# Two of the four expert planes of each token tile added in by accumulating transfers of GpSimd's queue

## The chip, the cores and the metric

The kernel runs on one core of a Trainium2 chip (trn2). The metric is device time in microseconds (us); lower is better. The core has TensorE (PE in the profile), VectorE (DVE), ScalarE (ACT), GpSimd (POOL) and SyncE (SP), and 16 DMA engines that serve the queues of all of them.

## The reference

One layer of an encoder on 512 tokens of 1024 numbers: RMS norm, an input projection, a retention part and a pooling part, an output projection added to x; then a mixture of 32 experts, of which each token takes four; then a last RMS norm. The end is what matters here:

```
x = x + concat(ret, pool) @ w_out
x = x + moe(rms_norm(x), ...)      # sum over the token's 4 experts of gate * expert(token)
y = rms_norm(x, norm_final_w)
```

All inputs and outputs are float32. Each expert has a 1024 x 2048 and a 1024 x 1024 weight matrix, 12 MB together, and every expert is evaluated.

## The kernel before, in words

**Tiles.** The 512 tokens are four tiles (`NT` = 4, `t` = 0 to 3) of 128 tokens, one on each partition. The residual x after the mixer is kept in DRAM as `x_kept`. Each expert e works on up to 88 rows (`CAP`), which are gathered by a matmul with a 0/1 matrix.

**The stream of weights.** SyncE loads every expert's weights in 12 chunks of 1 MB (`chunk`, `place`, L610 and L596) into 12 raw slots. ScalarE makes the high half of the float16 split (`act_high`, L421), VectorE the low half (`dve_low`, L424), and TensorE multiplies (`product`, L445; `pe_down`, L480). A slot is loaded anew when VectorE's count `low_ready` says that it has been split. The instructions of each engine are in an order written out by hand (`stage` in each block).

**The planes.** Results of experts 0 to 29 are scattered as rows to DRAM by indirect DMAs of GpSimd (`pool_scatter`, L506). The tensor `planes` has 4 x 512 rows: plane k holds for each token the scaled output of its k-th choice. Rows of the last two experts aren't scattered. They are added by TensorE from `y_kept` and `y_last` with matrices of gates.

**The ending.** It is the function `rest` in each engine's block, reached through `ending` (L538).

- SyncE (L695): loads `x_kept` into `total[:, t, :]` for the four tiles (L698, 512 KB each, `kept_loaded[t]`), then for i = 0 to 7 loads `pair(i)` (L704, 1 MB each, `pair_loaded[i]`): two planes of tile t = i // 2, planes 0 and 1 for even i, planes 2 and 3 for odd i. A pair goes where a raw slot was, so each waits for `low_ready`. Then it stores each tile when `out_ready` says that it is done (L707).
- VectorE (L1861): `add_planes(t)` waits for the tile's loads and adds three planes into `total[:, t, :]`, one instruction each (L1866, L1867, L1869), every one waited for (`step`). `add_last(t)` (L1871) adds what TensorE has in PSUM, after `bias_done` t + 1. `finish(t)` (L1876) does the last norm: four small instructions on the sum of squares that ScalarE made (`inverse_root`, L1483; ScalarE's L1120), and one product with the norm's weight (L1880). The order by hand is below.
- TensorE (L1439): for each tile products with the two last experts' rows (`kept`, `last`), then `plane(t)`, which waits for `pair_loaded[2 * t + 1]` and adds plane 3 by a product with the identity (all L1442, as they go through `add`).
- GpSimd (L787): nothing. Its last work is the scatter of expert 29.

```
add_planes(0)
add_planes(1)
add_last(0)
add_planes(2)
finish(0)
add_last(1)
add_planes(3)
finish(1)
add_last(2)
finish(2)
add_last(3)
finish(3)
```

Of the kernel before, what the change touches and what calls it, by code (L numbers as in the profile page):

```python
# [26 lines left out]
ALU = mybir.AluOpType  # L27
# [8 lines left out]
P = 128  # L36
# [16 lines left out]
def build_program(nc, x, norm_mix_w, w_in, ret_norm_w, w_pool, pool_scale, w_out, norm_ffn_w, w_router,  # L53
                  b_router, w_gu, b_gu, w_down, b_down, norm_final_w, rope, decay, small, zeros, out):
    _, S, D = x.shape
    E = w_router.shape[2]
    F = w_down.shape[2]
    NT = S // P
# [22 lines left out]
    planes = nc.dram_tensor("planes", [ROWS_K, D], F32, kind="Internal").ap()  # L81
    nothing = nc.dram_tensor("nothing", [1, P], F32, kind="Internal").ap()

    with ExitStack() as ctx:
# [3 lines left out]
        def sem(name):  # L88
            return ctx.enter_context(nc.semaphore(name))
# [242 lines left out]
        kept_loaded = [sem(f"kept_loaded{t}") for t in range(NT)]  # L332
        pair_loaded = [sem(f"pair_loaded{i}") for i in range(2 * NT)]
        scattered = sem("scattered")
# [45 lines left out]
        total = reg_vg[:, 0:4096].rearrange("p (t d) -> p t d", t=NT)  # L380

        def pair(i):
            return raw(raw_slot(E // 2, 0, DN_CH + i) if i < 6 else i - 6).rearrange("p (k d) -> p k d", k=2)
# [7 lines left out]
        def raw_slot(h, q, c):  # L391
            if isinstance(h, int) and nth(2 * h + q, c) < RAW:
                return phase(c)
            return TURN[(c - DN_CH - RAW) % SLOTS]
# [6 lines left out]
        def raw(slot):  # L401
            if slot < RAW:
                return ring[:, slot, :]
            return (x_sb[:, 0:2].rearrange("p t d -> p (t d)"), x_sb[:, 2:4].rearrange("p t d -> p (t d)"),
                    extra[:, :], reg_vg[:, 4096:4096 + SLOT], reg_d, reg_r)[slot - RAW]
# [158 lines left out]
        def _(sp):  # L564
# [130 lines left out]
            def rest():  # L695
                sp.wait_ge(gathered, 2 * E)
                for t in range(NT):
                    sp.dma_start(total[:, t, :], x_kept[t * P:(t + 1) * P, :]).then_inc(kept_loaded[t], 16)  # L698
                sp.wait_ge(scattered, 16 * (E - 2))
                for i in range(2 * NT):  # L700
                    t, k = i // 2, 2 * (i % 2)
                    sp.wait_ge(low_ready, nth(E, DN_CH + i) - SLOTS + 1 if i < 6 else nth(E, i - 6) + 1)
                    src = planes.rearrange("(k t p) d -> t p k d", k=TOP_K, t=NT)[t, :, k:k + 2, :]
                    sp.dma_start(pair(i), src).then_inc(pair_loaded[i], 16)  # L704
                for t in range(NT):
                    sp.wait_ge(out_ready, t + 1)
                    sp.dma_start(out_d[:, t, :], total[:, t, :]).then_inc(out_stored, 16)  # L707
                sp.wait_ge(out_stored, 16 * NT)
# [4 lines left out]
        @block.gpsimd  # L713
        def _(pool):
            pool.memset(ones[:, :], 1.0).then_inc(consts_made, 1)
            pool.memset(pT[:, :, 0:PADS], 0.0).then_inc(pad_ready, 1)

            pool.wait_ge(win_high, 4)
            pool.tensor_tensor(win_half(win_split(1)[:, 1], 1), win_half(win(1), 1), win_half(win_split(1)[:, 0], 1),
                               ALU.subtract).then_inc(win_pool_low, 1)  # L720

            pool.wait_ge(rw_loaded, 16)
            for t in range(NT):
                pool.wait_ge(silu_ready, t + 1)
                pool.tensor_tensor(gate_sb[:, t, :], gate_sb[:, t, :], rw_sb, ALU.mult).then_inc(gate_ready, 1)

            step = 0
            pool.wait_ge(pad_ready, 1)
            for n, g in enumerate(reversed(range(H))):
                emptied(pool, ("z", 16 + n))  # L730
                src = pT[:, g, :]
                if n:
                    pool.wait_ge(pooled_ready, n)
                w = 1
                while w < WINDOWS[g]:
                    dst = psum_a if src is not psum_a else psum_b

                    pool.tensor_tensor(dst[:, w:PADS + S], src[:, w:PADS + S], src[:, 0:PADS + S - w], ALU.add)\
                        .then_inc(pool_step, 1)
                    pool.memset(dst[:, 0:w], 0.0).then_inc(pool_step, 1)  # L740
                    step += 2
                    pool.wait_ge(pool_step, step)
                    src = dst
                    w *= 2

                pool.tensor_tensor(src[:, PADS:2 * PADS], src[:, PADS:2 * PADS], corr[:, g, :], ALU.mult)\
                    .then_inc(window_ready, 1)


            pool.wait_ge(small_loaded, 16)  # L750
            pool.wait_ge(window_ready, H)
            pool.tensor_copy(slot_row[64:SCAT, :], no_row[64:SCAT, :].to_broadcast([SCAT - 64, E]))\
                .then_inc(spare_placed, 1)
            pool.tensor_copy(more_row[64:SCAT, :], no_row[64:SCAT, :]).then_inc(spare_placed, 1)
            pool.wait_ge(bgu_loaded, 32)
            pool.tensor_scalar(bgu_raw[:, F:2 * F], bgu_raw[:, F:2 * F], 1.0, None, ALU.add).then_inc(bgu_shifted, 1)
            pool.wait_ge(zeroed, 16 * TOP_K)

            def add_rows(e):
                if e:  # L760
                    pool.wait_ge(scattered, 16 * e)
                pool.wait_ge(row_ready, 2 * e + 2)
                pool_scatter(pool, slot_row[0:SCAT, e:e + 1]).then_inc(scattered, 16)

            for e in range(E - 2):
                add_rows(e)

            most = most_slots(pool)

            def last_added():  # L770
                pool.wait_ge(scattered, 16 * (E - 2))

            def one(e, b, n):
                pool.wait_ge(more["meta"], n)
                pool.tensor_tensor(pool_pad[0:64, :], no_row[0:64, :], no_row[0:64, :], ALU.add)                    .then_inc(more["pad"], 1)
                pool.wait_ge(zeroed, 16 * TOP_K)
                pool.wait_ge(more["pad"], n)
                pool.wait_ge(more["row"], n)
                pool_scatter(pool, more_row[0:SCAT, 0:1]).then_inc(more["stored"], 16)
                pool.wait_ge(more["stored"], 16 * n)  # L780

            def skip(n):
                pool.sem_inc(more["pad"], 1)
                pool.dma_start(nothing, small[0:1, 0:P]).then_inc(more["stored"], 16)
                pool.wait_ge(more["stored"], 16 * n)

            def rest():  # L787
                pool.nop()

            ending(pool, most, rest, one, skip, last_added)  # L790


# [682 lines left out]
        def _(dve):  # L1475
            steps = [0]

            def step(ins):
                ins.then_inc(dve_step, 1)
                steps[0] += 1  # L1480
                dve.wait_ge(dve_step, steps[0])
# [379 lines left out]
            def rest():  # L1861
                steps[0] = done
                def add_planes(t):
                    dve.wait_ge(kept_loaded[t], 16)
                    dve.wait_ge(pair_loaded[2 * t], 16)
                    step(dve.tensor_tensor(total[:, t, :], total[:, t, :], pair(2 * t)[:, 0, :], ALU.add))  # L1866
                    step(dve.tensor_tensor(total[:, t, :], total[:, t, :], pair(2 * t)[:, 1, :], ALU.add))  # L1867
                    dve.wait_ge(pair_loaded[2 * t + 1], 16)
                    step(dve.tensor_tensor(total[:, t, :], total[:, t, :], pair(2 * t + 1)[:, 0, :], ALU.add))  # L1869

                def add_last(t):  # L1871
                    dve.wait_ge(bias_done, t + 1)
                    xs = total[:, t, :].rearrange("p (b c) -> p b c", b=2)
                    dve.tensor_tensor(xs, ps[:, 2 * t:2 * t + 2, :], xs, ALU.add).then_inc(acc_ready, 1)

                def finish(t):  # L1876
                    inverse_root(12 + t, 1, D)
                    if t == 0:
                        dve.wait_ge(fin_loaded, 16)
                    dve.scalar_tensor_tensor(total[:, t, :], total[:, t, :], rstd[:, 12 + t, 0:1], fin_w,  # L1880
                                             ALU.mult, ALU.mult).then_inc(out_ready, 1)
# [13 lines that stand above are left out]
# [65 lines left out]
```

## Time and profile before

| | |
|---|---|
| time, median of 3 runs | 1230.32 us (1228.8 to 1230.8) |
| time of the profiled execution | 1229.5 us |
| its span | 1227.7 us |
| PE / DVE / ACT / POOL busy | 94% / 90% / 77% / 7% |
| from DRAM read / written | 443.26 MB / 24.38 MB |
| mean rate of the DMA engines | 373 GB/s |

The span runs from the first to the last instruction of one profiled execution; 1.8 us of its time lie around it. Starts are in us from the span's start. In a row of the timeline the first number is the start and the second how long it took (of x2 and more, from the first start to the last end); in brackets stands how long the engine had been idle before and what ended that. A row of an engine's queue ("SPq", "POOLq") is the issue of a transfer, not the transfer. An issue's row in the DMA view gives the size and the us from the issue's start to landing.

### The profile page before, as it was taken

Reading aid. Unit: us, or ns where it says so; the run is one execution under the profiler, and the core shown is the slowest. Engines: PE = TensorE matmul, PEld = TensorE weight load, DVE = VectorE, ACT = ScalarE, POOL = GpSimd, SP = SyncE. Lnnn points to the kernel's source line nnn. Section 1 sums busy time; section 2 is a strip of 40 time slices with the busy share of each in tenths; the row PEclk is TensorE's granted clock in tenths of the full one; section 3 lists DMA queues with packets and bytes.
Section 4 is the critical chain, followed back from the end, with each engine's and each line's share of the span. In section 5 each row is a group of like instructions: output and inputs, shape, how many; then the busy total and the mean of one; then the engine's idle time right before and its main releaser. Section 6 shows DMA issues by size and latency. Waiting matters only on the chain.

```text
span 1227.7 us, 40078 instructions
## 1 busy us (share of the span) xinstructions
PE 1150.9 (94%) x17576; PEld 890.1 (73%) x17577; DVE 1107.3 (90%) x804; ACT 939.4 (77%) x825; POOL 88.2 (7%) x69
## 2 busy tenths in 40 slices
PE   5999999899999999999999999899999999998995
PEld 3454655888888888887777878777787877787862
DVE  5856576999999999999999999999999999999987
ACT  4434345889888888888888888888888888888861
POOL 0110400010000000000000000000000000000000
PEclk9999999999999999999999999999999999999998
DMA  9605774999999999999999999999999999999993
GB/s 347 229 10 206 273 276 162 396 406 420 421 420 420 420 420 421 420 421 419 421 421 419 420 419 420 417 420 419 418 420 415 418 408 420 410 420 407 419 355 122
DMA packets 73143, 457.80 MB, mean 373 GB/s; under 512 B 10034, under 2 KB 10546, under 8 KB 23520
## 3 DMA queue, kind: packets, MB, share of 16 engines
q1 hardware_dynamic: 68480, 445.30, 88.8%
q0 software_dynamic: 3360, 7.93, 1.7%
q8 instruction: 140, 2.29, 0.8%
q10 hardware_dynamic: 1152, 2.19, 0.6%
q14 instruction: 11, 0.09, 0.0%
HBM read 443.26 MB, written 24.38 MB: 381 GB/s over the span
## 4 chain that ended last, share of the span: by engine, by line
DMA 38%; DVE 25%; PE 22%; issue 10%; ACT 4%; DVEq 0%; SPq 0%; ACTq 0%
DMA ring<-in_w_gu_dram 37%; DVE ring L425 18%; PE ps L1156 8%; PE ps L448 5%; ACT ring L422 3%; PE ps L485 3%; PE ps L1259 2%; PE ps L441 1%; DVE arena L529 1%; DVE arena L523 1%; DVE arena L519 1%; PE ps L1196 1%; DMA ring<-in_w_in_dram 1%; PE ps L1442 1%; PE ps L1184 1%
## 5 line engine op out<-in xcount | busy, mean ns | idle before, releaser
L448 PE MATMUL ps<-arena,ring 128*128 128x88 f16 x12288 | 515.2, 206 | 4.7 <-issue 4.0
L448 PEld LDWEIGHTS ps<-arena,ring 128*128 128x128 f16 x12288 | 501.3, 101 | 19.6 <-issue 5.4
L425 DVE SCALAR_TENSOR_TENSOR ring<-ring 128x2048 f16<-128x2048 f32 x196 | 444.4, 2285 | 22.1 <-ACT ring L422 21.7
L422 ACT ACTIVATE ring<-ring 128x2048 f16<-128x2048 f32 x196 | 372.6, 1910 | 89.5 <-DMA ring<-in_w_gu_dram 50.4
L485 PE MATMUL ps<-ring,arena 128*88 128x512 f16 x1536 | 352.8, 380 | 2.9 <-DVE arena L529 2.3
L425 DVE SCALAR_TENSOR_TENSOR ring<-arena,ring 128x2048 f16<-128x2048 f32 x156 | 348.9, 2284 | 2.4 <-ACT ring L422 2.0
L422 ACT ACTIVATE ring<-arena 128x2048 f16<-128x2048 f32 x156 | 293.2, 1906 | 23.9 <-DMA arena<-in_w_down_dram 11.5
L485 PEld LDWEIGHTS ps<-ring,arena 128*88 128x88 f16 x1536 | 175.2, 121 | 126.2 <-DVE arena L529 2.6
L507 POOL DMA_INDIRECT planes<-arena,slot_row x30 | 62.4, 2081 | 929.1 <-ACT arena L532 900.1
L441 PEld LDWEIGHTS ps<-arena 128*128 128x128 f16 x2048 | 85.6, 100 | 8.5 <-issue 2.1
L441 PE MATMUL ps<-arena 128*128 128x88 f16 x2048 | 90.6, 205 | 1.2 <-issue 1.0
L1156 PE MATMUL ps<-ring,arena 128*128 128x512 f16 x384 | 87.7, 387 | 3.2 <-DVEq L1504 3.2
L425 DVE SCALAR_TENSOR_TENSOR ring<-extra,ring 128x2048 f16<-128x2048 f32 x32 | 73.2, 2286 | 1.5 <-ACT ring L422 1.1
L1156 PEld LDWEIGHTS ps<-ring,arena 128*128 128x128 f16 x384 | 37.9, 99 | 47.4 <-DVEq L1504 3.6
L422 ACT ACTIVATE ring<-extra 128x2048 f16<-128x2048 f32 x32 | 61.1, 1909 | 4.6 <-PE ps L448 3.4
L470 PE MATMUL ps<-own,late 128*128 128x88 f16 x512 | 27.7, 209 | 36.9 <-DVE arena L519 32.5
L470 PEld LDWEIGHTS ps<-own,late 128*128 128x128 f16 x512 | 23.5, 101 | 50.0 <-DVE arena L519 46.6
L497 ACT ACTIVATE arena<-ps 128x704 f16<-128x704 f32 x64 | 47.3, 739 | 1.3 <-PE ps L441 1.3
L1259 PE MATMUL ps<-ring,arena 128*128 128x512 f16 x192 | 42.4, 379 | 0.2 <-issue 0.2
L532 ACT ACTIVATE arena<-ps,slot_gate 88x512 f32<-88x512 f32 x60 | 37.2, 669 | 0.0
L1259 PEld LDWEIGHTS ps<-ring,arena 128*128 128x128 f16 x192 | 18.7, 99 | 22.3 <-issue 1.0
L526 ACT ACTIVATE arena<-arena 128x704 f16<-128x704 f32 x32 | 25.0, 781 | 11.1 <-DVE arena L523 11.1
(171 smaller groups left out, 610.2 us busy)
## 6 DMA issues: line engine op xcount, KB each, us to landing
ring<-in_w_gu_dram SPq DMA_DIRECT2D x130, 1024.0 KB, 25.7
arena<-in_w_gu_dram SPq DMA_DIRECT2D x94, 1024.0 KB, 24.4
ring<-in_w_down_dram SPq DMA_DIRECT2D x66, 1024.0 KB, 24.6
arena<-in_w_down_dram SPq DMA_DIRECT2D x62, 1024.0 KB, 24.8
extra<-in_w_gu_dram SPq DMA_DIRECT2D x32, 1024.0 KB, 25.9
ring<-in_w_in_dram SPq DMA_DIRECT2D x4, 2048.0 KB, 13.1
ring<-in_w_out_dram SPq DMA_DIRECT2D x2, 2048.0 KB, 8.5
arena<-planes SPq DMA_DIRECT2D x4, 1024.0 KB, 22.3
```

The costliest lines, as they stand in the source:

```text
L422: return act.activation(split_of(slot)[:, 0, :], raw(r), ACT.Copy, scale=SCALE_W)
L425: return dve.scalar_tensor_tensor(split_of(slot)[:, 1, :], raw(r), SCALE_W, split_of(slot)[:, 0, :], ALU.mult, ALU.subtract)
L441: mm = pe.matmul(o, parts[:, i, t, d * P:(d + 1) * P], onehot[:, t, :], start=(t == 0), stop=(t == NT - 1), skip_group_check=True)
L448: mm = pe.matmul(o, w[:, i, cols], src[:, j, k, :], start=start and n == 0, stop=stop and n == 2, skip_group_check=True)
L470: pe.matmul(GU[:, b, j * CAP:(j + 1) * CAP], bgu_parts[:, gu_cols(b, j)], own[:, bass.ds(e, 1)].to_broadcast([P, CAP]), start=(j == 0), st ...
L485: mm = pe.matmul(rows[:, half, :], acts[:, j, f, :], w[:, i, col:col + 512], start=f == 0 and n == 0, stop=f == KD - 1 and n == 2, skip_gr ...
L497: return act.activation(xT[:, q, i].rearrange("p (a k) c -> p a (k c)", a=2), src, ACT.Copy)
L507: return pool.indirect_dma_start(out=planes, out_offset=bass.IndirectOffsetOnAxis(ap=rows, axis=0), in_=y_row[0:SCAT, :], in_offset=None, ...
L526: return act.activation(act_parts(0, acts), gub[:, 1], ACT.Copy, scale=ACT_SCALE)
L532: return act.activation(rows[0:CAP, half * 512:(half + 1) * 512], out_of[:, half, :], ACT.Copy, scale=scale)
L1156: mm = pe.matmul(bank(("z", n)), lhsT, rhs, start=(k == 0 and step == 0), stop=(k == KD - 1 and step == 2))
L1259: mm = pe.matmul(bank(("out", m)), mixT[:, i, k, t * P:(t + 1) * P], w[:, j, col:col + 512], start=(n == 0 and step == 0), stop=(n == KD - ...
```

## The change

SyncE loads only the odd pairs (planes 2 and 3). Planes 0 and 1 of each tile are added into `total[:, t, :]` in SBUF by eight DMAs of GpSimd's queue with `accum_op=ALU.add`, 512 KB each: plane 0 of tiles 0 to 3, each after its `kept_loaded[t]`, then plane 1 of tiles 0 to 3, each after the landing of the tile's first. Both count on `pair_loaded[2 * t]`. VectorE's `add_planes` waits for 32 there and keeps one sum, that of plane 2.

```diff
@@ SyncE, rest @@
                 sp.wait_ge(scattered, 16 * (E - 2))
-                for i in range(2 * NT):
-                    t, k = i // 2, 2 * (i % 2)
+                for i in range(1, 2 * NT, 2):
+                    t, k = i // 2, 2
                     sp.wait_ge(low_ready, nth(E, DN_CH + i) - SLOTS + 1 if i < 6 else nth(E, i - 6) + 1)
@@ GpSimd, rest @@
-                pool.nop()
+                pool.wait_ge(scattered, 16 * (E - 2))
+                for k in range(2):
+                    for t in range(NT):
+                        if k == 0:
+                            pool.wait_ge(kept_loaded[t], 16)
+                        else:
+                            pool.wait_ge(pair_loaded[2 * t], 16)
+                        row = (k * NT + t) * P
+                        pool.dma_start(total[:, t, :], planes[row:row + P, :], accum_op=ALU.add)\
+                            .then_inc(pair_loaded[2 * t], 16)
+                for t in range(NT):
+                    pool.wait_ge(pair_loaded[2 * t], 32)
@@ VectorE, rest, add_planes @@
-                    dve.wait_ge(kept_loaded[t], 16)
-                    dve.wait_ge(pair_loaded[2 * t], 16)
-                    step(dve.tensor_tensor(total[:, t, :], total[:, t, :], pair(2 * t)[:, 0, :], ALU.add))
-                    step(dve.tensor_tensor(total[:, t, :], total[:, t, :], pair(2 * t)[:, 1, :], ALU.add))
+                    dve.wait_ge(pair_loaded[2 * t], 32)
                     dve.wait_ge(pair_loaded[2 * t + 1], 16)
                     step(dve.tensor_tensor(total[:, t, :], total[:, t, :], pair(2 * t + 1)[:, 0, :], ALU.add))
```

## Rows read from the trace of the kernel before

**Rows 1.** The page's slices: 40 equal parts of the span, busy tenths.
```profile
DVE  5856576999999999999999999999999999999987
...
DMA  9605774999999999999999999999999999999993
```

**Rows 2.** The timeline of the ending, VectorE: last split, first and last sums.
```profile
1183.54 4.49 DVE L425 SCALAR_TENSOR_TENSOR ring<-ring 128x2048 f16<-128x2048 f32 x2 [0.70 <-ACT ring L422]
1189.70 1.23 DVE L1866 TENSOR_TENSOR arena<-arena 128x1024 f32<-128x1024 f32 x1 [1.66 <-DMA arena<-planes]
...
1200.43 1.22 DVE L1874 TENSOR_TENSOR arena<-ps,arena 128x1024 f32<-128x1024 f32 x1 [1.91 <-PE ps L1442]
1201.57 1.21 DVE L1866 TENSOR_TENSOR arena<-arena,ring 128x1024 f32<-128x1024 f32 x1
...
1204.08 1.23 DVE L1869 TENSOR_TENSOR arena<-arena,ring 128x1024 f32<-128x1024 f32 x1
```

**Rows 3.** The same timeline, VectorE from tile 1's last sum to the end.
```profile
1207.51 1.22 DVE L1874 TENSOR_TENSOR arena<-ps,arena 128x1024 f32<-128x1024 f32 x1
...
1212.42 0.15 DVE L1487 TENSOR_SCALAR var<-ss 128x1 f32<-128x1 f32 x1
...
1214.59 1.22 DVE L1874 TENSOR_TENSOR arena<-ps,arena 128x1024 f32<-128x1024 f32 x1
...
1217.02 0.15 DVE L1487 TENSOR_SCALAR var<-ss 128x1 f32<-128x1 f32 x1 [1.21 <-ACT ring L1120]
...
1219.40 1.22 DVE L1874 TENSOR_TENSOR arena<-ps,arena 128x1024 f32<-128x1024 f32 x1
...
1223.00 1.28 DVE L1880 SCALAR_TENSOR_TENSOR arena<-arena,rstd 128x1024 f32<-128x1024 f32 x1
```

**Rows 4.** The timeline, TensorE: last weights, plane 3 of tiles 0 and 3.
```profile
1182.90 10.56 PE L485 MATMUL ps<-ring,arena 128*88 128x512 f16 x48 [2.31 <-DVE arena L529]
...
1198.44 1.88 PE L1442 MATMUL ps<-arena,sm 128*128 128x512 f32 x4
...
1212.18 1.88 PE L1442 MATMUL ps<-ring,sm 128*128 128x512 f32 x4
```

**Rows 5.** SyncE's queue, single issues: last weights, first and last kept tile.
```profile
1155.91 0.33 SPq L416 DMA_DIRECT2D ring<-in_w_down_dram  x1
1157.20 0.33 SPq L698 DMA_DIRECT2D arena<-x_kept  x1
1164.11 2.12 SPq L698 DMA_DIRECT2D arena<-x_kept  x1
```

**Rows 6.** DMA view of these three issues: KB, us to landing.
```profile
ring<-in_w_down_dram SPq DMA_DIRECT2D x1, 1024.0 KB, 26.1
arena<-x_kept SPq DMA_DIRECT2D x1, 512.0 KB, 26.1
arena<-x_kept SPq DMA_DIRECT2D x1, 512.0 KB, 22.9
```

**Rows 7.** First and last of eight pair loads: issue, then landing.
```profile
1166.92 1.46 SPq L704 DMA_DIRECT2D arena<-planes  x1
arena<-planes SPq DMA_DIRECT2D x1, 1024.0 KB, 22.7
...
1189.13 2.31 SPq L704 DMA_DIRECT2D ring<-planes  x1
ring<-planes SPq DMA_DIRECT2D x1, 1024.0 KB, 18.0
```

**Rows 8.** Stretches: length, engines' busy us (instructions), PEclk, DMA share, GB/s.
```profile
1182.00:1196.00 14.00, 13.10 (x55) 7.15 (x56) 10.23 (x8) 6.68 (x8) 0.00 (x0) 1.00 1.02 395
1196.00:1206.00 10.00, 10.00 (x25) 4.43 (x24) 7.81 (x10) 1.59 (x4) 0.00 (x0) 1.00 0.49 200
```

**Rows 9.** The scatter's line: GpSimd's durations min/median/max in ns, then landing.
```profile
L507 POOL DMA_INDIRECT planes<-arena,slot_row x30: 911/2460/3090, 270.3 to 1157.1; - x30
...
DMA to landing us min/median/max: 7.8/9.8/10.5
```

## The prediction

> **What bounds the kernel now.** I read the page's slices first. VectorE and the DMA engines stand at 9 tenths nearly from slice 8 on, and both fall off only in the last two slices [rows 1]. So the stream of weights is limited by transfers and splitting together, and the change doesn't touch it: all its edits lie in the ending. The timeline of the ending comes next. VectorE does the last split of weights until 1188.0, then waits 1.66 us for the first planes, adds, and at 1200.43 starts tile 0's last sum after a wait for TensorE [rows 2]. From there it hardly stops: three sums until 1205.3 [rows 2], the norm of tile 0, tile 1's last sum at 1207.51, and so on to 1224.3 [rows 3]; the store of tile 3 fills the rest of the 1227.7. TensorE does the last weights from 1182.90, then 16 products of the ending, and is through with tile 3 at 1212.18 + 1.88 = 1214.06, 5.3 us before VectorE takes it up at 1219.40 [rows 3, 4]. So from 1200.4 on VectorE's sums set the end, and behind them, 5.3 us lower, TensorE.
>
> Third, the transfers under it. SyncE's queue is long: the last weights, issued at 1155.91, land 26.1 us later, at 1182.0; the first kept tile at 1157.20 + 26.1 = 1183.3, the last at 1164.11 + 22.9 = 1187.0 [rows 5, 6]. The eight pairs land from 1166.92 + 22.7 = 1189.6 to 1189.13 + 18.0 = 1207.1 [rows 7]: seven steps in 17.5 us, 2.5 us for 1 MB. In the stretch to 1196 the engines are all busy, and from 1196 to 1206 half of them (share 0.49) while pairs keep landing at the same pace [rows 8]. So some engines have emptied their part by 1196 and the others decide when a transfer lands, and on these there is no gap between 1183 and 1207.
>
> **VectorE's arithmetic.** Call A0 to A3 the starts of L1874 for the four tiles; before, they are 1200.43, 1207.51, 1214.59 and 1219.40. Where no sum of planes is between (tile 2 to 3) the step is 4.81 us: ScalarE's squares are in by 2.43 us, the norm takes the rest [rows 3]. With one sum left (1.23) after L1874 (1.22) the sum ends within these 2.43, so each step becomes 4.81. Otherwise, if tile t's planes are ready at R(t), the sum (1.23) and the norm (from L1487 at 1212.42 to L1874 at 1214.59, 2.17 [rows 3]) give the next start at R(t) + 3.45. So:
>
> - A0 = the later of 1200.43 and R(1) + 1.3
> - A1 = the later of A0 + 4.81 and R(2) + 3.45
> - A2 = the later of A1 + 4.81 and R(3) + 3.45
> - A3 = A2 + 4.81, and not before TensorE's 1214.06
>
> Where A3 moves, the end moves with it.
>
> **What is removed.** Eight sums, L1866 and L1867 for each tile, 8 x 1.23 = 9.8 us of VectorE. Four lie before 1200.43, where it waits for transfers and TensorE, and are worth nothing. Four lie behind: 4.9 us by their own time. By the steps, A3 could be 1200.43 + 3 x 4.81 = 1214.86 in place of 1219.40: 4.5 us less, and 0.8 above TensorE's bound. Also removed are four issues of SyncE, whose queue is only waiting; nothing.
>
> **What is added.** Eight transfers of 512 KB on GpSimd's queue. None can be issued ahead of the first kept tile at 1183.3, after the last weights (1182.0), so the stream of weights and TensorE's last 48 products are not delayed. GpSimd has nothing else to do, so its waits hold up nobody but its own later issues, and its wait at the end costs nothing as VectorE ends later. But these transfers take turns with SyncE's on the same DMA engines, which have no gap then [rows 8].
>
> The price of an accumulating transfer isn't in the trace. From below: as a plain one, 1.25 us for 512 KB (half of 2.5). It must however fetch the target as well as the addend, so 1 MB is read for 512 KB added. At the rate of the pair loads that is 2.5 us [rows 7]. From above: if reading one, reading the other and writing back came one after another, 3.75 us. I take 2.5: the nearest row is one that reads 1 MB.
>
> The Trainium skill (Collectives: The Full Stack, "The bandwidth ceiling: the fold count and why AG ≠ RS ≠ AR") says that a transfer with a sum is slower not for the sum but since it needs two source reads, and gives a measured ratio of 1.93; by that ratio, as an estimate, the eight would take 19.3 us of the engines' time in place of my 20. No run here shows it yet; it speaks against this change.
>
> **The sum.** Of the pairs' 8 MB half are taken from SyncE's queue (10.0 us less), and the accumulating transfers bring 8 x 2.5 = 20.0. The last landing moves from 1207.1 to 1217.1, and it is R(3), since plane 1 of tile 3 is last in GpSimd's queue. With the queues taking turns, the landings of GpSimd's are 2.5 + 1.25 = 3.75 us apart: R(2) = 1213.35, R(1) = 1209.6. The first round's four fill the queue for some 15 us, so the second round's waits for the first cost no gap. Then A0 = 1210.9, A1 = the later of 1215.7 and 1216.8 = 1216.8, A2 = 1221.6, A3 = 1226.4, which is 7.0 us later than 1219.40. SyncE's odd pairs would land 7.5 us apart, the last with R(3) at 1217.1, and TensorE would end at 1219.0, under A3. So 1229.5 + 7.0 = 1236.5 for the profiled execution. The median of the runs stands 0.8 above the profiled one, so 1237.3.
>
> GpSimd must also issue. Its scatter, the nearest row, took 0.91 to 3.09 us, median 2.46 [rows 9], with VectorE splitting beside it. The Trainium skill (SBUF — State Buffer, "SBUF: two separate sides") has VectorE and GpSimd share a port pair by an exclusive lock, which can keep GpSimd from writing descriptors. By the row's lowest price eight issues are 7.3 us, by its highest 24.7. Against 30 us of transfers (10 of SyncE, 20 of its own) both are hidden, so the sum stays.
>
> **The rivals.**
>
> *The transfers are hidden, and VectorE's sums are really saved.* This needs R(1) by 1199.1, R(2) by 1201.8 and R(3) by 1206.6; then A3 = 1214.86 and the median 1225.8. It decides at R(1): above 1203.7 (A3 = R(1) + 15.7) the kernel is no longer faster. For it: GpSimd's transfers are short, and half of the DMA engines are idle from 1196 on [rows 8]. Against it: by first come the first round alone goes ahead of any tile's second, and a pair with two planes of tile 0, which landed at 1189.6, becomes two rounds over all tiles. Chance 0.11.
>
> *The plain price.* The last landing stays at 1207.1, 2.5 us apart: R(1) = 1202.1, R(2) = 1204.6. Then A0 = 1203.4, A1 = 1208.2, A2 = 1213.0, A3 = 1217.8: 1.6 us less, 1228.7. If instead each issue takes 2.46 us and lands 9.8 us from its start, as the scatter [rows 9], tile 1's second starts at 1183.4 + 5 x 2.46 = 1195.7 and lands at 1205.5: A3 = 1221.2, 1.8 us more, 1232.1. So no difference that can be told. For it: the scatter's rows don't look dear. Against it: two reads. Chance 0.18.
>
> *Triple price.* The last landing is 1227.1, 5 us apart: R(1) = 1217.1, R(2) = 1222.1. A0 = 1218.4, A1 = 1225.6, A2 = 1230.5, A3 = 1235.3: 15.9 more, 1246.2. Chance 0.14.
>
> *One at a time.* If each of the eight takes the scatter's whole 9.8 us [rows 9] with nothing beside it, R(3) = 1183.4 + 78.4 = 1261.8 and A3 = R(3) + 8.3 = 1270.1: 50.7 more, 1281. Against it: they wait for each other only within a tile. Chance 0.04.
>
> **How the numbers follow.** The doubled price has the remaining 0.53. A measurement of this kernel can tell about 0.2% (2.5 us) from no change. Faster by more: the first rival and a little of the plain price, 0.12. Within: the rest of the plain price, 0.16. Slower: 0.72. The range leaves out the first rival and one at a time and takes in the plain price at its lower end and the triple price at its upper: 1227.0 to 1247.5.
>
> **What would show it.** In the profile after: the last second-round landing near 1217 and the queue of GpSimd with 4 MB and more than twice the share of a plain 4 MB; VectorE idle before its one sum of tile 1 until about 1209.6, with a DMA of GpSimd as the one that ended it; L1874 near 1210.9, 1216.8, 1221.6, 1226.4; L1866 and L1867's sums gone; the weights' landings and L485's start at 1182.9 unmoved. Wrong is the forecast if R(3) is by 1211 (A3 at or under 1219.4 by that term), if VectorE waits for SyncE's odd pairs or TensorE in place of GpSimd's transfers, or if a split of weights moves.

## The result

The changed kernel takes 1239.2 us (median of 4 runs, 1237.07 to 1239.47) against 1230.1 before (the median with a fourth run): a ratio of 1.0068, interval 1.0056 to 1.0081, so 6.9 to 10.0 us slower. The forecast was 1237.3. The profiled execution took 1239.47 us with a span of 1237.2.

The ending of the changed kernel, VectorE. Lines have moved: the sum of plane 2 is L1877 (was L1869), the tile's last sum L1882 (was L1874), the norm's first instruction L1498 (was L1487), its product L1888 (was L1880).

```profile
1185.79 4.50 DVE L425 SCALAR_TENSOR_TENSOR ring<-ring 128x2048 f16<-128x2048 f32 x2 [0.70 <-ACT ring L422]
1210.17 1.23 DVE L1877 TENSOR_TENSOR arena<-arena 128x1024 f32<-128x1024 f32 x1 [19.88 <-DMA arena<-planes]
1212.81 1.23 DVE L1877 TENSOR_TENSOR arena<-arena 128x1024 f32<-128x1024 f32 x1 [1.42 <-DMA arena<-planes]
1214.07 1.22 DVE L1882 TENSOR_TENSOR arena<-ps,arena 128x1024 f32<-128x1024 f32 x1
1215.90 1.22 DVE L1877 TENSOR_TENSOR arena<-arena,ring 128x1024 f32<-128x1024 f32 x1 [0.60 <-DMA arena<-planes]
...
1219.33 1.22 DVE L1882 TENSOR_TENSOR arena<-ps,arena 128x1024 f32<-128x1024 f32 x1
...
1224.14 1.22 DVE L1882 TENSOR_TENSOR arena<-ps,arena 128x1024 f32<-128x1024 f32 x1
...
1228.94 1.22 DVE L1882 TENSOR_TENSOR arena<-ps,arena 128x1024 f32<-128x1024 f32 x1
```

In place of 1.66 us [rows 2], VectorE waits 19.88 us for the first tile, then 1.42 and 0.60 for the next two, each time for an accumulating transfer. Tile 0's last sum starts at 1214.07 in place of 1200.43 [rows 2]. From there the steps are 5.26, 4.81 and 4.80 us, where they had been 7.08, 7.08 and 4.81 [rows 2, 3]: the saved sums give back 4.1 us (18.97 to 14.87), but they do so from a start that is 13.6 us later.

GpSimd's own instructions are the issues of its transfers (L796). This is its timeline:

```profile
1184.20 1.91 POOL L796 DMA_DIRECT2D arena<-planes  x2 [22.52 <-DMA arena<-x_kept]
1186.36 0.86 POOL L796 DMA_DIRECT2D arena<-planes  x1 [0.25 <-DMA arena<-x_kept]
1187.62 0.87 POOL L796 DMA_DIRECT2D arena<-planes  x1 [0.40 <-DMA arena<-x_kept]
1194.04 0.86 POOL L796 DMA_DIRECT2D arena<-planes  x1 [5.55 <-DMA arena<-planes]
1198.98 0.86 POOL L796 DMA_DIRECT2D arena<-planes  x1 [4.07 <-DMA arena<-planes]
1203.01 0.86 POOL L796 DMA_DIRECT2D arena<-planes  x1 [3.17 <-DMA arena<-planes]
1206.78 0.86 POOL L796 DMA_DIRECT2D arena<-planes  x1 [2.91 <-DMA arena<-planes]
```

Each row of the second round starts when the first on its tile has landed: 4.9, 4.0 and 3.8 us apart. The last of them needs 11.6 us to land, by the DMA view of that one issue:

```profile
arena<-planes POOLq DMA_DIRECT2D x1, 512.0 KB, 11.6
```

so all is landed at 1206.78 + 11.6 = 1218.4, where before it was 1207.1 [rows 7]. The stretches of the same execution (columns as in rows 8):

```profile
1182.00:1196.00 14.00, 11.69 (x51) 6.39 (x50) 7.59 (x4) 6.29 (x7) 4.50 (x5) 0.88 0.92 261
1196.00:1206.00 10.00, 10.00 (x28) 4.65 (x26) 0.00 (x0) 2.56 (x4) 1.73 (x2) 1.00 1.04 235
```

The DMA engines are as busy as they can be from 1196 to 1206 (1.04) and move 235 GB/s; before, from 1182 to 1196 at a share of 1.02, they moved 395 [rows 8]. The half that was idle from 1196 on (0.49, [rows 8]) is now full too.

### The profile page after: what moved, and what is told of

The parts are those of the page before. It is cut to its first block, busy times and chain, and to the rows that moved or that the text cites. A ratio compares the mean times of both kernels' runs of the same rounds, so it can differ in the third digit from the quotient of the medians.

```text
span 1237.2 us, 40073 instructions
## 1 busy us (share of the span) xinstructions
PE 1154.5 (93%) x17576; PEld 892.6 (72%) x17577; DVE 1097.7 (89%) x796; ACT 939.5 (76%) x825; POOL 102.4 (8%) x77
## 3 DMA queue, kind: packets, MB, share of 16 engines
q10 hardware_dynamic: 1152, 2.19, 0.5%
## 4 chain that ended last, share of the span: by engine, by line
DMA 44%; DVE 22%; PE 21%; issue 9%; ACT 5%; DVEq 0%; SPq 0%; POOL 0%; ACTq 0%; POOLq 0%
DMA ring<-in_w_gu_dram 39%; DVE ring L425 16%; PE ps L1167 8%; PE ps L448 4%; ACT ring L422 3%; PE ps L1270 3%; DMA arena<-planes 2%; DMA arena<-x_kept 2%; PE ps L485 1%; PE ps L441 1%; DVE arena L519 1%; PE ps L1207 1%; DMA ring<-in_w_in_dram 1%; DVE arena L523 1%; DVE arena L529 1%
## 5 line engine op out<-in xcount | busy, mean ns | idle before, releaser
L485 PE MATMUL ps<-ring,arena 128*88 128x512 f16 x1536 | 354.3, 381 | 2.9 <-DVE arena L529 2.3
L485 PEld LDWEIGHTS ps<-ring,arena 128*88 128x88 f16 x1536 | 175.4, 121 | 127.5 <-issue 2.6
L507 POOL DMA_INDIRECT planes<-arena,slot_row x30 | 69.5, 2317 | 923.4 <-ACT arena L532 894.5
```

The costliest lines, as they stand in the source:

```text
L485: mm = pe.matmul(rows[:, half, :], acts[:, j, f, :], w[:, i, col:col + 512], start=f == 0 and n == 0, stop=f == KD - 1 and n == 2, skip_gr ...
L507: return pool.indirect_dma_start(out=planes, out_offset=bass.IndirectOffsetOnAxis(ap=rows, axis=0), in_=y_row[0:SCAT, :], in_offset=None, ...
```

## The experiments

All ratios are to the kernel before, on the same chip, with a 95% interval. The us behind a ratio are the median; "faster by" and "slower by" are worked out from the ratio. Line numbers shift from kernel to kernel: the sum of what TensorE has in PSUM is L1874 in the kernel before, and L1872 to L1888 in the others.

**1. Plain transfers.** They go to the slots of the even pairs, and planes 0 and 1 are not in the sum. (VectorE also waits for `kept_loaded`.)

```diff
-                        pool.dma_start(total[:, t, :], planes[row:row + P, :], accum_op=ALU.add)\
+                        i = 2 * t
+                        pool.wait_ge(low_ready, nth(E, DN_CH + i) - SLOTS + 1 if i < 6 else nth(E, i - 6) + 1)
+                        pool.dma_start(pair(i)[:, k, :], planes[row:row + P, :])\
```

> The same eight transfers of GpSimd's queue at the same places, but plain: they land in the slots of the even pairs, nothing is accumulated, and planes 0 and 1 are left out of the sum. Theory (an accumulating transfer costs the DMA engines twice a plain one, as it reads the target too): the last landing comes back from about 1218 to about 1208, L1874's last start to between 1217.8 and 1221.2, and the time to 1228.7 to 1232.1, a ratio of 0.999 to 1.002 to the kernel before. Rival (the loss is that of a second, software-issued queue and its waits in two rounds, whatever the transfers do): the time stays near 1239, a ratio of 1.006 to 1.008.

Measured: 0.9997 (0.9988 to 1.0005), 1229.4 us. The rival is out: second queue, waits and two rounds are all still there. VectorE's first sum and its last sum of TensorE's result, here L1885:

```profile
1201.08 1.23 DVE L1880 TENSOR_TENSOR arena<-arena 128x1024 f32<-128x1024 f32 x1 [15.35 <-DMA arena<-planes]
...
1218.60 1.22 DVE L1885 TENSOR_TENSOR arena<-ps,arena 128x1024 f32<-128x1024 f32 x1
```

The queues in the stretch from 1183 to 1220, first of the changed kernel, then of this one (packets, MB, share of 16 engines' time):

```profile
q0 software_dynamic: 1152, 4.19, 59.0%
q1 hardware_dynamic: 776, 2.95, 22.1%
```

```profile
q0 software_dynamic: 1152, 4.19, 31.0%
q1 hardware_dynamic: 977, 3.69, 24.6%
```

The same 1152 packets and 4.19 MB of GpSimd's queue take 59.0% of 37 us, 21.8 us, in place of 31.0%, 11.5 us. So an accumulating transfer costs the DMA engines 1.90 times a plain one.

**2. The sums left out.** In the kernel before, planes 0 and 1 are loaded and waited for, but not in the sum.

```diff
-                    step(dve.tensor_tensor(total[:, t, :], total[:, t, :], pair(2 * t)[:, 0, :], ALU.add))
-                    step(dve.tensor_tensor(total[:, t, :], total[:, t, :], pair(2 * t)[:, 1, :], ALU.add))
```

> The kernel before without the eight sums L1866 and L1867: all pairs are loaded and waited for, planes 0 and 1 are left out of the sum. It measures what the change could give at most. Theory (VectorE's sums after 1200.4 set the end): the steps between the starts of L1874 become 4.81 us, the last start 1214.9, 4.5 us less, a ratio of 0.996. Rival (the sums are hidden behind TensorE or the transfers): a ratio of 0.999 to 1.001.

Measured: 0.9966 (0.9954 to 0.9977), 1225.4 us. The sums are on the path, and what VectorE can give back is 4.2 us. The steps, in this kernel's timeline:

```profile
1202.57 1.23 DVE L1872 TENSOR_TENSOR arena<-ps,arena 128x1024 f32<-128x1024 f32 x1 [5.25 <-PE ps L1442]
...
1207.39 1.22 DVE L1872 TENSOR_TENSOR arena<-ps,arena 128x1024 f32<-128x1024 f32 x1
...
1212.20 1.22 DVE L1872 TENSOR_TENSOR arena<-ps,arena 128x1024 f32<-128x1024 f32 x1
...
1217.01 1.22 DVE L1872 TENSOR_TENSOR arena<-ps,arena 128x1024 f32<-128x1024 f32 x1
```

Each is 4.81 or 4.82 us. The first is later than forecast (1202.57, not 1200.43), since it waits for TensorE, whose 48 last products began at 1183.45 and took 12.14 us here (1182.90 and 10.56 before, [rows 4]).

**3. Another order of the transfers.**

```diff
-                for k in range(2):
-                    for t in range(NT):
+                for k, t in ((0, 0), (0, 1), (1, 0), (1, 1), (0, 2), (0, 3), (1, 2), (1, 3)):
```

> The changed kernel with its accumulating transfers in the order plane 0 of tiles 0 and 1, plane 1 of tiles 0 and 1, then the same for tiles 2 and 3. Theory (the DMA engines' work sets the last landing): R(3) stays near 1218, tiles 0 and 1 are ready some 6 us earlier, and L1874's last start is R(3) + 8.3, about 2 us before that of the changed kernel: a ratio of 1.004 to 1.006. Rival (the wait from one accumulation on a tile to the next counts, since now only one other transfer lies between): gaps in the queue move R(3) out by 3 us or more and the kernel is as slow as the changed one or slower, 1.007 to 1.011.

Measured: 1.0074 (1.0061 to 1.0087), 1238.8 us: my theory's ratio was wrong and the rival's fits. R(3) is where the theory had it, though (issued at 1211.66, 6.2 us to land, 1217.9). GpSimd's timeline shows what I had left out:

```profile
1196.76 2.65 POOL L795 DMA_DIRECT2D arena<-planes  x3 [2.95 <-DMA arena<-planes]
1209.38 0.86 POOL L795 DMA_DIRECT2D arena<-planes  x1 [9.97 <-DMA arena<-planes]
1211.66 0.86 POOL L795 DMA_DIRECT2D arena<-planes  x1 [1.41 <-DMA arena<-planes]
```

GpSimd waits 9.97 us for the first round of tile 2, which stands behind plane 1 of tile 1 in the queue, and near the end the engines have only half their load:

```profile
1206.00:1209.40 3.40, 3.40 (x9) 1.52 (x8) 1.71 (x2) 1.44 (x3) 0.02 (x1) 1.00 0.48 96
```

R(2) is 1214.8, and by the prediction's own steps A1 = 1214.8 + 3.45 = 1218.3, the measured one being 1218.27. I had let R(3) alone bind. So the order by rounds isn't what makes the change slow, and this one gives nothing back: tiles 0 and 1 come earlier, tile 2 doesn't.

**4. Half of the accumulations.** Tiles 2 and 3 alone.

```diff
-                for i in range(1, 2 * NT, 2):
+                for i in (0, 1, 2, 3, 5, 7):
...
-                    for t in range(NT):
+                    for t in (2, 3):
```

(VectorE keeps its three sums for tiles 0 and 1.)

> Accumulating transfers for tiles 2 and 3 alone (four in place of eight); tiles 0 and 1 as in the kernel before. Theory (double price, and the queues take turns packet by packet): 5 us of plain loads go and 10 us come, so the last landing is 5 us later than before, near 1212, and SyncE's pairs for tile 1 are held back to about 1208, so that L1874's last start is about 1223.7, 4.3 us more: a ratio of 1.0035. Without the turn taking R(3) alone would bind: 1220.4, 1 us more, a ratio of 1.001. Rival (a fixed loss of the second queue, whatever its length): 1.006 or more.

Measured: 1.0021 (1.0012 to 1.0030), 1232.3 us. Both figures of the theory miss, one on each side (1.0035 with turn taking, 1.001 without); a fixed loss of the second queue is out. SyncE's pairs are held back, but less than I worked out: tile 1's third sum, forecast after 1208, starts at 1204.07. The next wait, for tile 2, isn't for an accumulating transfer either, but for SyncE's pair:

```profile
1204.07 1.23 DVE L1883 TENSOR_TENSOR arena<-arena 128x1024 f32<-128x1024 f32 x1 [3.50 <-DMA arena<-planes]
1205.33 1.22 DVE L1888 TENSOR_TENSOR arena<-ps,arena 128x1024 f32<-128x1024 f32 x1
1208.18 1.23 DVE L1883 TENSOR_TENSOR arena<-arena,ring 128x1024 f32<-128x1024 f32 x1 [1.62 <-DMA ring<-planes]
```

So it is the landings of SyncE's pairs, later than before, that set the end here.

With two tiles the second round's wait is no longer covered (the DMA share from 1196 to 1206 is 0.85), so SyncE has the engines alone for part of the time. That last link is argued from the share, not tried.

**5. GpSimd adds by itself.**

```diff
-                pool.nop()
+                for t in (2, 3):
+                    pool.wait_ge(pair_loaded[2 * t], 16)
+                    pool.tensor_tensor(pair(2 * t)[:, 0, :], pair(2 * t)[:, 0, :], pair(2 * t)[:, 1, :], ALU.add)\
+                        .then_inc(pool_step, 1)
```

(VectorE adds plane 2 and then this sum for tiles 2 and 3.)

> The kernel before, with no accumulating transfer: GpSimd itself adds plane 1 to plane 0 of tiles 2 and 3 in the pair's slot while it has nothing else to do, and VectorE adds that sum, so two of its sums after 1200.4 go. Theory (VectorE's sums set the end, and only the transfers' work spoiled the change): L1874's last start comes 2.5 us earlier, a ratio of 0.998. Rival (GpSimd's and VectorE's instructions with two inputs from SBUF hold each other up): VectorE's sums beside GpSimd's get longer or wait, a ratio of 1.000 or more.

Measured: 0.9987 (0.9976 to 0.9997), 1229.2 us: faster than before by 1.6 us, not 2.5. The rival's mechanism is there beside the theory's. VectorE and GpSimd in this kernel's timeline:

```profile
1205.58 2.35 POOL L790 TENSOR_TENSOR ring<-ring 128x1024 f32<-128x1024 f32 x1 [2.64 <-DMA ring<-planes]
...
1206.03 1.91 DVE L1493 TENSOR_TENSOR nwt<-rstd 128x1 f32<-128x1 f32 x1
1207.97 0.16 DVE L1494 SCALAR_TENSOR_TENSOR nwt<-nwt,var 128x1 f32<-128x1 f32 x1
```

One number for each partition, 0.16 us otherwise, takes 1.91, until GpSimd's sum ends at 1207.93. In this execution the gain is all but gone: from tile 0's last sum to tile 2's it is 14.04 us, in place of 14.16 [rows 2, 3]. So the 1.6 us of the ratio (interval 0.4 to 3.0) aren't explained by this trace.

**6. TensorE takes a plane as well.** As 5, and:

```diff
+                    if t == 3:
+                        add(t, ident, pair(2 * t + 1)[:, 0, :])
```

(VectorE leaves out plane 2 of tile 3.)

> As the one with GpSimd's sums, and TensorE adds plane 2 of tile 3 as well (one more product with the identity, 1.7 us), so VectorE has one sum left for tile 3. Theory: TensorE ends at about 1215.8, VectorE's last L1874 starts there, 3.5 us earlier than before, a ratio of 0.997. Rival (TensorE becomes the bound, or its clock falls in the ending as it did in some profiles, where its 48 last products took 12.2 in place of 10.6 us): no better than the kernel with GpSimd's sums alone, 0.998 to 1.000.

Measured: 0.9983 (0.9972 to 0.9993), 1228.6 us, 2.1 us faster than before in place of 3.5. In its profile TensorE's 48 last products took 12.15 us and tile 0's last sum came only at 1203.53, and again GpSimd's sum (2.35 us) held up VectorE, here a sum of 1.23 us (from tile 0's last sum to tile 3's it is 17.12 us in place of 18.97, [rows 2, 3]):

```profile
1204.12 2.35 POOL L790 TENSOR_TENSOR ring<-ring 128x1024 f32<-128x1024 f32 x1 [2.64 <-DMA ring<-planes]
1204.67 2.89 DVE L1876 TENSOR_TENSOR arena<-arena,ring 128x1024 f32<-128x1024 f32 x1
```

**7. No chain between the rounds.** Plane 1 is not in the sum.

```diff
-                            pool.wait_ge(pair_loaded[2 * t], 16)
+                            i = 2 * t
+                            pool.wait_ge(low_ready, nth(E, DN_CH + i) - SLOTS + 1 if i < 6 else nth(E, i - 6) + 1)
-                        pool.dma_start(total[:, t, :], planes[row:row + P, :], accum_op=ALU.add)\
+                        pool.dma_start(pair(2 * t)[:, 0, :] if k else total[:, t, :], planes[row:row + P, :], accum_op=ALU.add)\
```

> The changed kernel with the second round accumulating into the slot of the even pair in place of the token tile, so that it needs no wait for the first; the same accumulating transfers in the same order, and plane 1 is left out of the sum. Theory (the first round fills the queue for as long as the second waits, so the price of the transfers alone counts): the last landing and the time as in the changed kernel, a ratio of 1.006 to 1.008. Rival (the chain of two rounds costs): 1.003 or less.

Measured: 1.0059 (1.0045 to 1.0073), 1237.9 us. The interval overlaps that of the changed kernel (1.0056 to 1.0081), and the rival's 1.003 is out. VectorE still waits 20.75 us for tile 0 though all eight issues are out by 1191. So in the changed order the waits of one round for the other are worth some 1.1 us by the ratios, which the intervals don't tell from nothing; the transfers' own time is the loss. Nor is it the target shared by two transfers that makes them slow, as here half of them have another.

**8. Nothing beside them.**

```diff
                 pool.wait_ge(scattered, 16 * (E - 2))
+                pool.wait_ge(pair_loaded[2 * NT - 1], 16)
```

> The changed kernel with GpSimd's first accumulating transfer held back until SyncE's last pair has landed, so that it runs without a second queue beside it. Theory: SyncE's pairs, alone, are all landed by about 1198; the accumulating transfers then land 2.5 us apart with nothing beside them, 20 us in all after the first's start, the last near 1222, and L1874's last start near 1231: a ratio of 1.009 to 1.011. Rival (side by side the two queues hinder each other, and each is fast alone): accumulating transfers land less than 2 us apart and the ratio is 1.005 or less.

Measured: 1.0090 (1.0074 to 1.0107), 1241.6 us. The issues of the second round start at the landings of the first, so this timeline of GpSimd is a clock of them:

```profile
1196.60 3.69 POOL L797 DMA_DIRECT2D arena<-planes  x4 [37.46 <-DMA ring<-planes]
1202.48 0.86 POOL L797 DMA_DIRECT2D arena<-planes  x1 [2.20 <-DMA arena<-planes]
1204.95 0.86 POOL L797 DMA_DIRECT2D arena<-planes  x1 [1.60 <-DMA arena<-planes]
1207.41 0.86 POOL L797 DMA_DIRECT2D arena<-planes  x1 [1.59 <-DMA arena<-planes]
```

The first three are 2.47 and 2.46 us apart, with nothing beside them, and the fourth comes 3.63 us later. The last of all eight lands at 1211.04 + 9.4 = 1220.4, so from the first landing, at 1196.60 + 5.6 = 1202.2, it is 2.6 us for each of the seven that follow: the price taken in the prediction (2.5), measured alone. SyncE's last pair had landed at 1196.5.

**9. TensorE takes two planes of tile 3.** The kernel before, with no transfer and no sum on GpSimd. (VectorE leaves out these two sums.)

```diff
+                    if t == 3:
+                        pe.wait_ge(pair_loaded[2 * t], 16)
+                        add(t, ident, pair(2 * t)[:, 1, :])
                     pe.wait_ge(pair_loaded[2 * t + 1], 16)
+                    if t == 3:
+                        add(t, ident, pair(2 * t + 1)[:, 0, :])
```

> The kernel before, with planes 1 and 2 of tile 3 added by TensorE through the identity (two more products pairs, 3.4 us) in place of VectorE's L1867 and L1869 for that tile; no accumulating transfer and no sum on GpSimd. Theory (VectorE's sums set the end, TensorE lies 5.3 us under them, and GpSimd's sums gave little since they held VectorE up): TensorE ends at 1217.5, the last L1874 starts there, 1.9 us earlier than before, a ratio of 0.9985 or, with TensorE's clock down in the ending, 1.000. Rival (GpSimd's sums were worth their whole 2.5 us, and TensorE's products are what cost): no better than the kernel before.

Measured: 0.9984 (0.9973 to 0.9996), 1228.5 us, as the theory has it. TensorE is now the one that VectorE meets last:

```profile
1218.54 1.23 DVE L1880 TENSOR_TENSOR arena<-ps,arena 128x1024 f32<-128x1024 f32 x1 [0.32 <-PE ps L1442]
```

Kernels 5, 6 and 9 are all a little faster than the kernel before, by 0.13% to 0.17%, and their intervals overlap; 9 is the simplest.

## Why the prediction was right, and where it was off

**What bounds the ending.** Right: VectorE's sums (experiment 2, 4.2 us of the 4.5 worked out).

**The doubled price.** Right, and it is the cause: experiment 1 takes away the accumulation and with it the whole loss (it changes the target too, but in experiment 7 half of the transfers have another target and the loss stays); experiment 8 measures 2.5 us for each. By the busy time of the queue the factor is 1.90, a little under the "more than twice" that the prediction named as a sign. The Trainium skill (Collectives: The Full Stack, "The bandwidth ceiling: the fold count and why AG ≠ RS ≠ AR") says for reduce-scatter against all-gather, between ranks, that the add is slower by its two source reads, with a measured 1.93: the ratio here agrees, though the transfers are of another kind. That the second read is the reason stays the page's, as no run here separates reading from adding.

**The landings.** Here a term was mis-sized. The forecast had them evenly 3.75 us apart, to R(1) = 1209.6, R(2) = 1213.35 and R(3) = 1217.1. They came at 1212.8, 1215.9 and 1218.4, so 3.2, 2.5 and 1.3 us late. The first round's were 4.9, 4.0 and 3.8 us apart and the second round's only 2.7, 3.1 and 2.5. A part of the lateness can be seen at the start: the prediction held that these engines have no gap, but with half of the pairs' bytes gone from SyncE's queue they were not full until GpSimd's transfers had begun. The first stretches of the changed kernel (columns as in rows 8):

```profile
1182.00:1184.00 2.00, 0.84 (x8) 0.58 (x6) 2.00 (x1) 1.77 (x4) 0.00 (x0) 1.00 0.74 299
1184.00:1186.00 2.00, 0.85 (x2) 0.42 (x3) 1.30 (x3) 2.00 (x2) 1.80 (x2) 0.76 0.57 215
```

That is 1.4 us of the engines' time unused (before, their share from 1182 to 1196 was 1.02, [rows 8]), about the 1.3 by which the last landing is late. And the two queues didn't end together: SyncE's last pair landed at 1214.6, not with R(3), so from there on GpSimd's transfers had the engines to themselves. Why the landings draw together already before that isn't shown.

**The steps.** VectorE's arithmetic was right. With the landings as measured it gives A0 = 1212.8 + 1.3 = 1214.1, A1 = 1215.9 + 3.45 = 1219.3, A2 = 1224.1 and A3 = 1228.9; L1882 starts at 1214.07, 1219.33, 1224.14 and 1228.94. So A3 is 2.5 us later than forecast (1226.4), all of it from R(2), and the median is 1.9 us above its forecast. The price of a transfer was right and their even spacing was not.

**The start of the ending.** The forecast had L485's start unmoved, and named a moved split as a way to be wrong. The last splits and L485 did move, by 2.25 us (L485 at 1185.15 against 1182.90 [rows 4]). But they aren't on the path that set the end. This is the chain that ended last in the changed kernel, from its view of the critical path (start, length, what):

```profile
1159.21 24.40 DMA arena<-x_kept
...
1184.20 1.91 POOL arena L796 x2
...
1186.36 16.36 DMA arena<-planes
...
1203.01 12.87 DMA arena<-planes
...
1215.90 1.24 DVE arena L1877
```

It goes back through two accumulating transfers to the first kept tile, which landed at 1183.6 against 1183.3 before, and the last weights landed at 1157.92 + 24.4 = 1182.3 against 1182.0 [rows 5, 6]: what the transfers wait for had moved by 0.3 us alone. Why L485 was late isn't shown. In the five experiments built on the changed kernel it starts between 1180.59 and 1182.90, in the four built on the kernel before between 1183.45 and 1184.40, and four of those five have accumulating transfers, which speaks against a delay by them.

**The issues.** I bounded one by the scatter, 0.91 to 3.09 us; most take 0.86, and 0.53 where plain. Hidden either way. Two of them lie in the middle of VectorE's last splits (1185.79 to 1190.29) and took 0.86 and 0.87 like the others, so VectorE didn't hold up these issues. The lock that the Trainium skill describes (SBUF — State Buffer, "SBUF: two separate sides") shows here in the other direction, and the trace agrees: GpSimd's sum of two inputs held up VectorE's instructions with two inputs, 0.16 us to 1.91 and 1.23 to 2.89 (experiments 5 and 6).

**TensorE.** I had it wait for SyncE's pairs and end at 1219.0. The pairs landed 7.3 us apart (7.5 forecast), the last at 1184.32 + 30.3 = 1214.6, and TensorE ended at 1217.9 with no wait for them. No effect, as forecast. (Between the last weights and its end TensorE has 48 products; the 16 of the prediction are those up to tile 0's last sum. Its end was read rightly.)

**The plain price as a rival** said that its case would be "no difference that can be told": experiment 1 is 0.9997. It shows too that the change, even at the price of plain transfers, would have given up all of the 4.2 us: VectorE's first sum starts at 1201.08 there (1189.70 before, [rows 2]). I put that down to the first round over four tiles, which goes ahead of any tile's second; no run tried plain transfers in another order.

## What to carry to other kernels

An accumulating DMA isn't a free addition: where the DMA engines are the ones that are full, it costs twice its bytes, and it saves an engine's time only where transfers have slack. Ask in which order the pieces land: with half of the load in two rounds over all tiles, VectorE could start on the first tile only at 1201.1 even with plain transfers, 11.4 us later than before. And an idle GpSimd isn't free help beside VectorE, if both read two operands from SBUF.

## What the runs showed of the hardware

- TensorE's 48 last products took 10.56 us in seven profiles and 12.14 to 12.24 in four (the changed kernel and experiments 1, 2 and 6). In the changed kernel the granted clock of the stretch from 1182 to 1196 was 0.88 of 2.4 GHz, so a part of it was at the lower level, 1.2; before it was 1.00 [rows 8]. The other three have 0.88 or 0.89 in this stretch, and the six more with 10.56 us have 1.00. TensorE had been idle for 2.31 us ahead of them in all eleven, so that alone doesn't decide it. It matters only where VectorE waits for TensorE (experiments 2 and 6).
- An accumulating transfer of 512 KB took 5.4 us from issue to landing at the least (experiment 3; 5.6 in experiment 8), of which 2.5 are the engines' time, so a chain of two on one tile has some 3 us that only other transfers can fill.
